# Conditioning chunks in eight transfers each, two transfers under way, and new places of the steps

### What is the reference?

```python
mod = (silu(c) @ w_ada[l] + b_ada[l])[:, None, :]
shift1, scale1, gate1, shift2, scale2, gate2 = split(mod, 6, axis=-1)
h = rms_norm(x, norm1_w[l]) * (1.0 + scale1) + shift1
proj = h @ w_in[l]                       # 2832 columns
gq, gk, gv, gz, ga, gb, sq, sk, sv = split(proj, split_points, axis=-1)
o_g = ...   # causal conv, chunked gated delta rule (chunks of 64), gated RMSNorm
o_s = ...   # sliding window attention, window 128
x = x + gate1 * (concatenate([o_g, o_s], axis=-1) @ w_out[l])
h2 = rms_norm(x, norm2_w[l]) * (1.0 + scale2) + shift2
x = x + gate2 * ((silu(h2 @ w_gate[l]) * (h2 @ w_up[l])) @ w_down[l])
```

### Which lines change?

Chunks 4 to 11 of `w_ada` are loaded in eight transfers of 256 KB (one for each 128 rows), by `load_piece`, which lets at most two of its transfers be under way. The tail part's later pieces of `w_in` go through the same function. TensorE waits on the count of pieces instead of on a buffer's own semaphore. The tables of places of all mixing steps, of the output steps and of chunks 4 to 11 are new for both parts; two rows of them are shown.

```diff
@@ PLACE_TAIL, two of its lines @@
-    ('E',): (-0.0841, 0.1574, 0.0149, -0.0409, -0.7001, -0.1137), ('KK',): (0.0248, 0.3431, 0.1777, 0.2559, -0.7145, 0.2475),
+    ('E',): (0.1250, 0.0738, -0.1575, -0.1868, -0.6731, -1.0199), ('KK',): (0.1808, 0.3277, -0.0082, 0.1623, -0.6869, -0.9504),
...
-HEAD = Part(0, HEAD_TILES, PLACE_HEAD, OUT_HEAD, {4: -0.0079, 5: 0.5352, 6: 0.9361, 7: 2.0609, 8: 2.4249, 9: 2.8476, 10: 3.7663, 11: 4.5727}, 8, 8)
-TAIL = Part(HEAD_TILES, SEQ_TILES - HEAD_TILES, PLACE_TAIL, OUT_TAIL, {4: 1.7695, 5: 2.4354, 6: 3.3228, 7: 4.2324, 8: 4.2585, 9: 6.1412, 10: 6.1615, 11: 6.8918}, 9, 24)
+HEAD = Part(0, HEAD_TILES, PLACE_HEAD, OUT_HEAD, {4: -0.7951, 5: -0.2063, 6: 1.4193, 7: 1.5438, 8: 2.1280, 9: 2.6110, 10: 3.8257, 11: 3.9626}, 8, 8)
+TAIL = Part(HEAD_TILES, SEQ_TILES - HEAD_TILES, PLACE_TAIL, OUT_TAIL, {4: 0.4584, 5: 2.3015, 6: 3.1442, 7: 4.5281, 8: 5.6806, 9: 6.8227, 10: 7.0930, 11: 7.5030}, 9, 11)
...
                 if wa_before[ci] is not None:
                     b, j = plan[("ada", wa_before[ci])]
                     e.wait_ge(full_[b], j + 1)
-                e.dma_start(out=wa[wa_of[ci]][:, :], in_=wada_d[ci]).then_inc(l_wa[wa_of[ci]], 16)
+                if ci < 4:
+                    e.dma_start(out=wa[wa_of[ci]][:, :], in_=wada_d[ci]).then_inc(l_wa[wa_of[ci]], 16)
+                    return
+                for kc in range(8):
+                    hs = slice(kc * 512, (kc + 1) * 512)
+                    load_piece(wa[wa_of[ci]][:, hs], wada_d[ci][:, hs])
+
+            pieces = [0]
+
+            def load_piece(out, in_):
+                q = pieces[0]
+                if q >= 2:
+                    e.wait_ge(l_piece[q % 2], 16 * (q // 2))
+                e.dma_start(out=out, in_=in_).then_inc(l_piece[q % 2], 16)
+                pieces[0] += 1
...
                     kc = ci - 4
-                    e.dma_start(out=win3[:, kc, 0:512], in_=win_v[:, kc, 0:512]).then_inc(l_wrest, 16)
-                    e.dma_start(out=win3[:, kc, 1536:2048], in_=win_v[:, kc, 1536:2048]).then_inc(l_wrest, 16)
-                    e.dma_start(out=win3[:, kc, 2080:2832], in_=win_v[:, kc, 2080:2832]).then_inc(l_wrest, 16)
+                    load_piece(win3[:, kc, 0:512], win_v[:, kc, 0:512])
+                    load_piece(win3[:, kc, 1536:2048], win_v[:, kc, 1536:2048])
+                    load_piece(win3[:, kc, 2080:2832], win_v[:, kc, 2080:2832])
...
+            def pieces_landed(count):
+                e.wait_ge(l_piece[0], 16 * ((count + 1) // 2))
+                e.wait_ge(l_piece[1], 16 * (count // 2))
+
+            def rest_landed():
+                if part.ns == 0:
+                    e.wait_ge(l_wrest, 16 * 8)
+                else:
+                    pieces_landed(part.pieces_per_chunk * 8)
+
             def ada(ci):
                 pt, _, filled = fill(("ada", ci))
-                e.wait_ge(l_wa[wa_of[ci]], 16 * (wa_turn[ci] + 1))
+                if ci < 4:
+                    e.wait_ge(l_wa[wa_of[ci]], 16 * (wa_turn[ci] + 1))
+                else:
+                    pieces_landed(part.pieces_per_chunk * (ci - 4) + 8)
                 for kc in range(8):
...
                     if (st == "z" or (part.ns and n >= part.fp)) and not rest_waited:
-                        e.wait_ge(l_wrest, 16 * part.wrest_loads)
+                        rest_landed()
                         rest_waited = True
```

More of the change, by code:

```diff
@@ L41, with __init__ @@
 PLACE_HEAD = {
[27 rows of a table removed]
[27 rows of a table added]
 }
 PLACE_TAIL = {
[16 rows of a table removed]
-    ('ored',): (None, None, 0.6386, 0.3500, None, None), ('osq',): (None, None, 0.4266, 0.1175, None, None),
[18 rows of a table removed]
[15 rows of a table added]
+    ('on',): (None, None, 0.8015, 0.9706, None, None), ('ored',): (None, None, 0.5063, 0.8400, None, None), ('osq',): (None, None, 0.2505, 0.1187, None, None),
[18 rows of a table added]
 }
 OUT_HEAD = {
[4 rows of a table removed]
[4 rows of a table added]
 }
 OUT_TAIL = {
[4 rows of a table removed]
[4 rows of a table added]
 }
 class Part:
-    def __init__(self, ns, nf, places, out_places, ada_at, wkv_loads, wrest_loads):
+    def __init__(self, ns, nf, places, out_places, ada_at, wkv_loads, pieces_per_chunk):
         self.places, self.out_places = places, out_places
@@ L132, in __init__ @@
         self.ada_at = ada_at
-        self.wkv_loads, self.wrest_loads = wkv_loads, wrest_loads
+        self.wkv_loads, self.pieces_per_chunk = wkv_loads, pieces_per_chunk
         groups = -(-nf // 4)
@@ L394, in build_program @@
         wa_of = [2, 0, 1, 2, 0, 1, 0, 1, 0, 1, 0, 1]
-        wa_turn = [sum(1 for k in range(ci) if wa_of[k] == wa_of[ci]) for ci in range(12)]
+        wa_turn = [sum(1 for k in range(ci) if wa_of[k] == wa_of[ci]) for ci in range(4)]
         wa_before = [max([k for k in range(ci) if wa_of[k] == wa_of[ci]], default=None) for ci in range(12)]
@@ L491, in build_program @@
         l_wa = [sem("loaded_wa%d" % i) for i in range(3)]
+        l_piece = [sem("loaded_piece%d" % i) for i in range(2)]
         l_ba = [sem("loaded_ba%d" % i) for i in range(2)]
```

### What does the profiler show before the change?

The page is one execution under the profiler, slowest core; times in us unless marked ns, Lnnn a source line. Parts: engine busy times, 40 slices in busy tenths (PEclk is TensorE's granted clock), DMA queues, the critical chain, the costliest instruction groups (busy, mean ns, idle before and its releaser), DMA issues.

```text
span 1313.8 us, 45136 instructions; the slowest of 8 cores (1302.6 to 1313.8 us)
## 1 busy us (share of the span) xinstructions
PE 1172.9 (89%) x17683; PEld 775.0 (59%) x17683; DVE 697.6 (53%) x1544; ACT 595.0 (45%) x1450; POOL 80.4 (6%) x125
## 2 busy tenths in 40 slices
PE   0478888888889999999999998788799999999998
PEld 0166665566666777777777776554344455565553
DVE  4224566567666576677767777778311222222222
ACT  1175555545556878778777773236311011010110
POOL 0101010111200000000000002000520000000000
PEclk9788899889898999999999997779899999999999
DMA  6916472641221001001010007725990200200101
GB/s 115 175 36 142 96 142 48 134 134 57 82 52 35 19 19 35 19 19 35 4 35 3 3 3 199 174 86 189 214 203 1 97 33 1 96 1 32 65 1 64
DMA packets 33507, 95.32 MB, mean 73 GB/s; under 512 B 4624, under 2 KB 7824, under 8 KB 31632
## 3 DMA queue, kind: packets, MB, share of 16 engines
q0 software_dynamic: 17168, 36.37, 16.0%
q1 hardware_dynamic: 16128, 55.96, 12.7%
HBM read 111.90 MB, written 16.78 MB: 98 GB/s over the span
## 4 chain that ended last, share of the span: by engine, by line
PE 83%; issue 6%; DVE 4%; DMA 3%; ACT 2%; POOL 0%; DVEq 0%; POOLq 0%; ACTq 0%
PE ps L998 19%; PE ps L770 14%; PE ps L1008 9%; PE ps L779 6%; PE ps L854 4%; PE ps L968 3%; PE ps L868 3%; PE ps L870 3%; PE ps L823 3%; DMA arena<-w_in 2%; PE ps L928 2%; PE ps L724 1%; DMA arena<-w_ada 1%; PE ps L709 1%; PE ps L907 1%
## 5 line engine op out<-in xcount | busy, mean ns | idle before, releaser
L998 PE MATMUL ps<-arena 128*128 128x384 bf16 (+1 forms) x1408 | 249.8, 341 | 0.7 <-issue 0.7
L770 PE MATMUL ps<-arena 128*128 128x256 bf16 x1472 | 200.7, 286 | 8.0 <-DMA arena<-w_in 4.5
L998 PEld LDWEIGHTS ps<-arena 128*128 128x128 bf16 x1408 | 138.1, 98 | 111.9 <-issue 3.0
L1175 ACT ACTIVATE arena<-ps 128x384 f32<-128x384 f32 (+1 forms) x88 | 45.5, 518 | 293.2 <-PE ps L998 293.2
L770 PEld LDWEIGHTS ps<-arena 128*128 128x128 bf16 x1472 | 139.4, 102 | 34.1 <-issue 9.1
L1470 DVE TENSOR_TENSOR arena<-arena,ps 128x384 bf16<-128x384 f32 (+1 forms) x88 | 51.7, 588 | 195.3 <-PE ps L998 190.3
L1008 PE MATMUL ps<-arena 128*128 128x512 bf16 x572 | 124.1, 379 | 0.0
L1357 DVE TENSOR_TENSOR arena<-arena,ps 128x512 bf16<-128x512 bf16 x128 | 87.6, 684 | 67.8 <-PE ps L870 64.1
L1059 ACT ACTIVATE arena<-ps,arena 128x128 bf16<-128x128 bf16 x256 | 92.7, 469 | 45.5 <-PE ps L756 45.0
L1348 DVE TENSOR_TENSOR arena<-ps,arena 128x256 bf16<-128x256 f32 x160 | 67.5, 422 | 77.9 <-PE ps L854 76.3
L870 PE MATMUL ps<-arena 64*64 64x32 bf16 x2560 | 100.8, 183 | 4.6 <-issue 4.2
(11 more groups left out here) (180 smaller groups left out, 1753.3 us busy)
## 6 DMA issues: line engine op xcount, KB each, us to landing
arena<-x SPq DMA_DIRECT2D x45, 512.0 KB, 4.1
arena<-w_ada POOLq DMA_DIRECT2D x12, 1024.0 KB, 10.3
x_rows<-arena SPq DMA_DIRECT2D x13, 512.0 KB, 2.9
arena<-x_rows SPq DMA_DIRECT2D x13, 512.0 KB, 3.2
y<-arena SPq DMA_DIRECT2D x13, 512.0 KB, 2.6
arena<-w_gate POOLq DMA_DIRECT2D x22, 256.0 KB, 9.5
arena<-w_up POOLq DMA_DIRECT2D x22, 256.0 KB, 9.5
arena<-w_down POOLq DMA_DIRECT2D x22, 256.0 KB, 18.8
```

The lines of the kernel that those rows point to most:

```text
L770: ins = mm(pt[:, 0:w], win3[:, kc, c0:c0 + 128], hT3[n % 2][:, kc, 0:w], kc == 0, kc == 7)
L998: ins = e.matmul(v3(pt[:, 0:size * 128], size), lhsT=blocks[k][:, kc, :], rhs=oT4[:, t0:t0 + size, kc, :], start=kc == 0, stop=kc == 7)
```

### What were the times without the change?

| what | value |
|---|---|
| median of 3 runs | 1317.19 us (1315.15 to 1317.31) |
| the profiled execution | 1315.37 us, span 1313.8 us on core 5 |
| spans of cores 0, 2, 4, 6 (head part) | 1302.6, 1306.3, 1307.2, 1310.1 us |
| spans of cores 1, 3, 5, 7 (tail part) | 1311.5, 1309.4, 1313.8, 1306.0 us |
| TensorE busy, core 5 | 1172.9 us (89%) |
| VectorE, ScalarE, GpSimd busy, core 5 | 697.6, 595.0, 80.4 us |
| chain that ended last, core 5 | PE 83%; issue 6%; DVE 4%; DMA 3%; ACT 2% |

### What was predicted before the run?

The prediction took TensorE to bound the kernel, busy for 89% of core 5's span. Of gains of 14 us (tail) and 6 us (head) the smaller counted: 1317 - 6 = 1311 us, range 1299 to 1323 us.

### Faster or slower?

The kernel now needs 0.75% more time.

The change makes the kernel slower: 1325.93 us median (1323.26 to 1326.93, 4 runs) against 1316.17 us of the kernel before (1314.98 to 1317.31, 4 runs), a ratio of 1.0075 with a 95% interval of 1.006 to 1.0091. Forecast was 1311 us.

A forecast was written before the change was run, and what follows sets the result against it.

The forecast's parts named there:

- Bulk transfers hold up small traffic: Between about 100 and 400 us, bulk transfers delay instruction fetching and loads of x; one group of four waits costs 9.8 us.
- the sum: The forecast's arithmetic: the kernel before less the head cores' gain, 1317 - 6 = 1311 us.
- The tail cores get 14 us back: On the tail part, a third of some 7 us idle in each of six stretches comes back, 14 us.
- The head cores get 6 us back: On the head part, about 4 us idle in each of three stretches, 12 us, of which half returns, 6 us.
- The smaller gain counts: Head cores end only a few us before tail cores, so the head part's 6 us counts, not the tail's 14 us.
- The way to the other side: Chunks and w_in columns land later than their steps; TensorE waits 0.5 us in each of some 20 slots, giving 1327 us.

### Why was the prediction wrong?

The main cause of the measured outcome is the limit of two transfers under way. A chunk of w_ada takes 17.6 us to land instead of 9.3 us (core 7, median), and TensorE waits for the last two: 4.8 and 6.8 us on core 7, 1.6 to 7.4 us in all on the other tail cores, 4.5 to 6.6 us in all on the head cores, where none waited for a chunk before. With four under way and nothing else altered the kernel took 1317.5 us instead of 1325.9 us, a ratio to the kernel before of 1.0005 (0.9983 to 1.0027) instead of 1.0075 (1.006 to 1.0091).

Point by point:

- **"Bulk transfers hold up small traffic", and idle time in the loading stretch comes back.** Right as to idle time on instruction issue: on core 7 between 90 and 300 us it fell from 12.4 to 3.6 us, and on the other tail cores from 16 to 18 us to 3 to 6 us. Up to about 240 us the tail cores were ahead: the transposes of tile 11 began at 241 us instead of 256 us on core 5, at 241 instead of 249 us on core 7. But not all of it came as idle time. On core 7 TensorE's idle time between 150 and 250 us stayed at about 10 us, and the granted clock rose from 0.90 and 0.83 to 0.97 and 1.00 in the two halves, a gain that the sum didn't have. Over the kernels two groups stand apart: 3.6 to 7.1 us of idle time on issue on core 7 with two or four transfers under way, 11.8 to 14.8 us with whole chunks or eight pieces. Between two and four pieces under way the tail cores don't agree (3.6 and 6.0 us on core 7, 3.2 and 2.5 us on core 5). What the issue waits for in those gaps no record shows; that it is the fetching of instructions stays a reading.
- **The tail cores get 14 us back** (a third of 7 us in each of six stretches of 50 us). This is the step that failed. It took the shorter queue as pure gain and left the rate out. A whole chunk of 1 MB took 8.8 us to land, and nothing said that an eighth of it lands in an eighth of the time; it takes 3.3 us. Two at a time that is 4 x 3.3 = 13 us for a chunk, and 15 us with 0.49 us of issue at each step; measured were 17.6 us. On the tail part a round of the queue is eleven transfers, about 21 us, and by 250 us the queue was behind the order. From tile 11 to tile 13 core 7 went from 8 us ahead to 15 us behind (311 against 296 us); in the same order with four under way the two tiles began at 248 and 298 us. The six stretches were too many as well: before the change the last of these loads had landed at 262 us on core 5, so the stretches from 250 to 400 us hold next to none of them.
- **The head cores get 6 us back** (half of 4 us in each of three stretches). Wrong too, and this is the term that the sum used. Core 4 had 8.9 us of idle time in those three stretches (1.0, 3.9 and 4.0 us), not 12. Between 100 and 250 us the head cores gained 0.1 to 3.4 us of idle time, with the new waits for chunks already counted. And from the last tile's transposes to the FFN they need longer: 239 to 240 us against 233 to 237 us. With four under way it is 238 to 241 us, with the new places and whole chunks 240 to 241 us, while with the old places and the limit of two it is 233 to 235 us on three of the four (240 us on core 6). No conditioning load is left by then. So these 2 to 7 us go with the new places rather than with the loads. Which of the places is open: putting the output steps' places back alone made the stretch 243 to 246 us and the kernel 1337.9 us.
- **"The smaller gain counts".** The head and tail cores do end within a few us of each other, so the slower part sets the time. Here neither part gained. With four under way the slowest tail core ends at 1308.1 us, 7.7 us sooner than before, and none of it shows, because the slowest head core ends at 1315.9 us.
- **The way to the other side**, chunks that land later than their steps are placed, at 1327 us: its mechanism is what happened, and its time is near the measured 1325.9 us. Its sum is not: it was 0.5 us in each of 20 slots, and it came on core 7 as two waits, of 4.8 and 6.8 us, with a mean granted clock of 0.81 in the 50 us around them. That the time came so near is in part luck. Slower was given a chance of 0.24, which was too little.
- **The range**, 1299 to 1323 us, ended 3 us short of the time.

The new places can't be called neutral either. With whole chunks they take the kernel to 1330.5 us (ratio 1.0088), and the old places with two pieces under way to 1329.2 us (1.0092). The new table is worth 13 us less with whole chunks than with four pieces under way (1330.5 against 1317.5 us). Whether the old table with four pieces under way would beat the kernel before, no run shows.

### What carries over to other kernels?

Before a limit is put on transfers under way, work out the rate that it leaves: bytes under way over the time that one transfer needs to land, against the rate at which the order of work asks for them. There can be an optimum between two costs, and it can be narrow: in the new order 2 x 128 KB under way starved TensorE (17.6 us for each chunk), 8 x 128 KB or whole chunks went with 12 to 15 us of idle time on issue, and 4 x 128 KB was the best of those tried. When loads and a table of places change together, run the two halves alone as well, but don't judge the pair by them: here each alone cost as much as both, and only another limit showed what the new places were worth. And look at the granted clock beside the idle time: a stretch can gain in matmuls with its idle time unchanged.

### What did the runs show of the hardware?

- TensorE's idle time on issue depends on how much GpSimd's queue has under way, not on how many bytes pass in the stretch: 12.5 MB of its loads passed between 90 and 300 us on core 7 in each of these kernels, with 3.6 to 14.8 us of idle time on issue. Four pieces against eight under way, with nothing else changed, gave 6.0 against 14.8 us (2.5 against 13.4 us on core 5).
- A 128 KB piece takes longer to land the more of them are under way, but much less than in proportion: 3.5 us with two, 4.4 with four, 6.3 with eight (medians of core 7).
- Small pieces occupy the DMA engines longer for the same bytes. Core 7, 90 to 300 us, GpSimd's queue (packets, MB, share of 16 engines), before and after:

```profile
q0 software_dynamic: 4752, 12.55, 33.3%
```

```profile
q0 software_dynamic: 12816, 12.56, 45.4%
```

- That is 36% more time of the engines for 2.7 times the packets. With four pieces to a chunk (8208 packets) it was 43.5%, and with eight pieces (12816 packets) it was 44.4% at four under way and 41.2% at eight, so the count of packets does not explain it alone.
- Two-tensor instructions of VectorE that read SBUF alone slow down while GpSimd runs one of its own. In the kernel before, on core 7, the three of 256 columns that began beside GpSimd's product took 0.76, 1.95 and 2.56 us; the other 125 of their kind took at most 0.43 us. The ten of 256 columns that began beside it and read PSUM took 0.41 to 0.43 us as always. In the changed kernel two in a row were hit, for 2.53 and 2.56 us, and TensorE waited 5.0 us for VectorE.
- The granted clock did not follow the waits for chunks alone. Its mean in core 7's stretch from 250 to 300 us was 0.81 with waits of 4.8 and 6.8 us in it, 0.93 with four under way and one wait of 2.1 us, but 0.86 before the change with none, where the idle time was in smaller pieces. On the tail cores between 150 and 200 us, with the new places, it was 0.83 with whole chunks and 0.93 to 0.97 with two pieces under way. TensorE was busy for 40.3 to 42.6 us of the 50 us in the one and for 44.7 to 46.0 us in the other.
